# Scan of a selective state-space mixer: one summed in-chunk matrix per head, and another order of exponents on ScalarE

## The chip, the cores and the metric

The kernel runs on one NeuronCore of a Trainium2 chip. The metric is device time in microseconds, the median of repeated runs; beside it stands one profiled execution of the same program. Engines are called PE (TensorE), DVE (VectorE), ACT (ScalarE), POOL (GpSimd) and SP (the queue that issues most transfers).

## The reference, cut to what matters

A block of 512 tokens goes through attention, a state-space mixer and an MLP, and then through a second network (a recurrent layer and latent attention). The change touches the mixer's scan alone. It has 32 heads of 64 features, 4 groups that share B and C (state size 128), chunks of 128 tokens, and runs forwards and backwards:

```
dt  = softplus(dt_raw + dt_bias)            # per token, direction and head
A_cs = cumsum(dt * A) in each chunk
M   = (C @ B.T) * exp(segsum(dt * A))       # lower triangle forwards, upper backwards
y_diag = M @ (x * dt)                       # in-chunk part
y_off  = C * exp(A_cs) @ state before the chunk
y = y_fwd + y_bwd + D * x
out = rms_norm(y * silu(z))
```

Both directions share x, B and C; they differ in dt, A and the triangle.

## The kernel before, in words

Weights arrive in slabs of 128x512 through a ring of four raw buffers. ACT rounds each to its high half (`hi_upto`, L595, the operation on L602), POOL subtracts to make the low half (`low`, L557, the operation on L560), and PE multiplies three products per 128-column block (`split_mm`, L1057). Seven slabs of high and low halves are in flight (`RING`), so the halves of slab n+7 wait until PE has used up slab n. `AHEAD` is 6.

The scan runs over 16 pairs of heads (`for i in range(PAIRS)` in the programs of ACT, PE and DVE; four pairs share a group). There is no planner at run time: every engine's queue is an order written out by hand, and `between(i)` lists which weight tiles PE multiplies inside pair i: the next pair's x tile (`xs`), in some pairs a `B` or `C` tile of the next group, output tiles of the group before (`so`), the next z tile (`z`), in pairs 0, 2 and 15 early gate tiles (`ga`). Pairs 0, 3, 4, 5, 8, 9 and 12 to 15 take six slabs, pair 1 four, pairs 2, 6, 7, 10 and 11 eight.

One pair runs so. PE turns x to tokens (L1188), at a group's start also B, and makes C B^T (L1201); then the xs tile; then the state sums (L1214, L1215); then the other tiles; then the 14 groups of in-chunk and state products into one bank (L1229 forwards in-chunk, L1232 and L1235 from states, L1237 backwards in-chunk) and signals y_done. Each in-chunk product needs M, which PE waits for ahead of them (L1220).

DVE, after y_done, adds D x (L1788) and multiplies by the gate (L1790), then for the next pair scales x four times (L1732: X_state_f and X_state_b with dt times decay, X_f and X_b with dt), makes the low half of the y just gated (L1720), at a group's start masks C B^T with the two triangles (L1740: CB_f, CB_b), multiplies the decays by C (L1744), takes the taps of the next x tile's convolution (L1651, L1658), runs the states (L1751 to L1762), then B or C taps where there are any, and multiplies M by CB_f and CB_b (L1774). Output tiles, the SiLU parts and the z gate follow, and it waits for y.

ACT, after y_done and DVE's gate, rounds y to b_hi (L719) and squares it (L614), then exponentiates the decays of C over 128x2048 (L692), rounds two slabs (L602), and for each direction makes the exponents of M with eight Abs operations over 128x128, each with a per-token bias (L701), and exponentiates them over 128x1024 (L704). The absolute value makes one formula do for both triangles; what lies on the wrong side is bounded and removed by the masks in CB. Only then does it load the next pair's rows of cumulated decays (`load_cs`, L674; 1 MB into `cs_rows`), and it goes on with the convolution's tanh (L643), weight slabs and the z tanh (L653).

POOL makes low halves and, at fixed places in that order, other things: the squares of pair i are added (L514) at the fourth slab after the first slab of `between(i + 1)` (the table `squares`, L517).

## Time and profile before

| | us |
|---|---|
| median of 3 runs | 1671.22 (1670.94 to 1672.29) |
| profiled execution, own time | 1672.88 |
| its span | 1671.0 |
| PE, DVE, POOL, ACT busy | 1605.2, 1029.1, 784.7, 744.9 |

The profile is one execution. A row of a timeline gives start, duration, engine, line, operation, output <- inputs, shape and count, and in brackets the idle time before it with what ended it. The recorded matmuls overlap (they are pipelined), so their pace is read from start to start; a product of fp32 operands leaves two records. DVE's operations overlap by some 0.08 us in the same way, ACT's by some 0.09.

### The profile page before, as it was taken

The page shows a single profiled execution, that of the slowest core. Times are in us where ns is not written, and L with a number is a line of the kernel's source. Part 1 is how long each engine was busy: PE and PEld are TensorE (multiplying, and loading weights), DVE is VectorE, ACT ScalarE, POOL GpSimd, SP SyncE. Part 2 cuts the span into 40 slices and gives each one's busy share as a digit, 9 for nine tenths or more (in the row PEclk, how much of TensorE's full clock was granted, in tenths as well). Part 3 has the DMA queues.
Part 4 walks back from the last instruction along what each step waited for, and adds up shares of the span by engine and source line. Part 5 has one row for each costly group of instructions (what it writes and reads, how often), then busy time and mean ns, then how long its engine had stood idle before and what let it go on. Part 6 is the DMA issues. An engine that isn't in the chain of part 4 may idle for free. (4 is left out here: it accounts for less than half of the span.)

```text
span 1671.0 us, 23864 instructions
## 1 busy us (share of the span) xinstructions
PE 1605.2 (96%) x8328; PEld 1330.6 (80%) x8328; DVE 1029.1 (62%) x1355; ACT 744.9 (45%) x1357; POOL 784.7 (47%) x546
## 2 busy tenths in 40 slices
PE   4899999999999999999999999999999999999997
PEld 4678888888888688888878888888888778877776
DVE  4788898898829878488533221212268875557562
ACT  2365566656624454422334241423457646423322
POOL 1245465555646701055735444444544466333424
PEclk9999999999999999999989999999999999999999
DMA  7243343443432300167613333333332243221202
GB/s 302 74 126 104 120 126 99 124 129 111 115 101 64 84 5 26 51 225 241 208 56 108 95 100 98 92 101 92 97 95 76 86 113 93 75 64 51 62 21 88
DMA packets 76245, 171.30 MB, mean 103 GB/s; under 512 B 8240, under 2 KB 8624, under 8 KB 72816
## 3 DMA queue, kind: packets, MB, share of 16 engines
q1 hardware_dynamic: 68832, 133.09, 27.8%
q10 hardware_dynamic: 7312, 36.83, 6.4%
q8 instruction: 67, 1.10, 0.3%
q14 instruction: 34, 0.28, 0.1%
HBM read 167.67 MB, written 2.23 MB: 102 GB/s over the span
## 5 line engine op out<-in xcount | busy, mean ns | idle before, releaser
L560 POOL TENSOR_TENSOR w_lo<-w_raw,w_hi 128x512 fp32r<-128x512 f32 x457 | 692.9, 1537 | 641.4 <-ACT w_hi L602 640.6
L1059 PE MATMUL bank<-a_hi,w_hi 128*128 128x512 f32 x1040 | 417.1, 401 | 10.9 <-DVE a_lo L1597 6.9
L1061 PE MATMUL bank<-a_hi,w_lo 128*128 128x512 f32 x1040 | 408.6, 393 | 0.0
L1060 PE MATMUL bank<-a_lo,w_hi 128*128 128x512 f32 x1040 | 408.2, 392 | 0.0
L602 ACT ACTIVATE w_hi<-w_raw 128x512 fp32r<-128x512 f32 x457 | 262.4, 620 | 156.2 <-PE bank L1061 129.5
L1059 PEld LDWEIGHTS bank<-a_hi,w_hi 128*128 128x128 f32 x1040 | 197.3, 190 | 58.5 <-issue 10.6
L1059 PE MATMUL bank<-b_hi,w_hi 128*128 128x512 f32 x600 | 236.5, 394 | 2.0 <-DVE gate_silu L2048 2.0
L1061 PE MATMUL bank<-b_hi,w_lo 128*128 128x512 f32 x600 | 234.7, 391 | 0.0
L1060 PE MATMUL bank<-b_lo,w_hi 128*128 128x512 f32 x600 | 234.5, 391 | 0.0
L1061 PEld LDWEIGHTS bank<-a_hi,w_lo 128*128 128x128 f32 x1040 | 197.0, 189 | 42.3
L1060 PEld LDWEIGHTS bank<-a_lo,w_hi 128*128 128x128 f32 x1040 | 197.3, 190 | 41.4 <-issue 1.9
L1059 PEld LDWEIGHTS bank<-b_hi,w_hi 128*128 128x128 f32 x600 | 113.2, 189 | 26.9 <-DVE gate_silu L2048 3.8
L1061 PEld LDWEIGHTS bank<-b_hi,w_lo 128*128 128x128 f32 x600 | 113.2, 189 | 24.1
L1060 PEld LDWEIGHTS bank<-b_lo,w_hi 128*128 128x128 f32 x600 | 113.1, 189 | 23.1
L1981 DVE SCALAR_TENSOR_TENSOR x_stream<-bank,small,x_stream 128x512 f32<-128x512 f32 x32 | 24.0, 751 | 140.4 <-PE bank L1061 140.4
L1974 DVE TENSOR_TENSOR tmp<-tmp 128x512 f32<-128x512 f32 x32 | 23.5, 735 | 119.5 <-ACT tmp L835 119.5
L701 ACT ACTIVATE M<-cs_rows,cs 128x128 f32<-128x128 f32 x256 | 78.0, 388 | 0.0
L1658 DVE SCALAR_TENSOR_TENSOR tmp<-bank,small,tmp 128x510 f32<-128x510 f32 (+1 forms) x96 | 71.9, 749 | 3.4
L514 POOL TENSOR_TENSOR square_sum<-square_sum,sq 128x512 f32<-128x512 f32 x31 | 41.0, 1323 | 65.2 <-ACT sq L614 65.2
L1573 DVE SCALAR_TENSOR_TENSOR ada_acc<-ada_piece,small,ada_acc 128x2048 f32<-128x2048 f32 x21 | 62.2, 2963 | 7.6 <-DMA ada_piece<-ada 6.2
L835 ACT ACTIVATE tmp<-bank 128x512 f32<-128x512 f32 x32 | 19.1, 597 | 99.0 <-PE bank L1061 99.0
L1294 PEld LDWEIGHTS bank<-v_and_ones,probs 128*128 128x128 f32 x512 | 60.2, 192 | 1.9 <-ACT gates_early L647 1.2
(327 smaller groups left out, 2473.7 us busy)
## 6 DMA issues: line engine op xcount, KB each, us to landing
w_raw<-ws SPq DMA_DIRECT2D x457, 256.0 KB, 2.8
cs_rows<-cs_scratch ACTq DMA_DIRECT2D x16, 1024.0 KB, 5.2
ada_piece<-ada ACTq DMA_DIRECT2D x16, 1024.0 KB, 5.6
ada_piece<-ada SPq DMA_DIRECT2D x8, 1024.0 KB, 14.9
x_stream<-x SPq DMA_DIRECT2D x1, 2048.0 KB, 16.1
x_stream<-x ACTq DMA_DIRECT2D x1, 2048.0 KB, 8.4
out<-x_stream SPq DMA_DIRECT2D x8, 256.0 KB, 2.1
rope_table<-rope ACTq DMA_DIRECT2D x1, 512.0 KB, 4.4
```

Of the source, the lines that this page charges most:

```text
L514: nc.gpsimd.tensor_tensor(sq_sum[:, :], first[:, :], sq[n % 2][:, :], ALU.add).then_inc(sq_added, 1)
L560: nc.gpsimd.tensor_tensor(wlo[b][:, :], raw[n % RAW_RING][:, :], r32(whi[b][:, :]), ALU.subtract)\
L602: A(whi[n % RING][:, :], raw[n % RAW_RING][:, :], ACT.Copy).then_inc(hi_done, 1)
L701: a(A(Dm[:, r, w], csB[:, r, w], ACT.Abs, bias=csT[:, c, h:h + 1]))
L1059: mm(out, lh, rh, start=first, stop=False)
L1060: mm(out, lh, rl, start=False, stop=False)
L1061: return mm(out, ll, rh, start=False, stop=last)
L1294: ins = mm(OQ[h % 2][:, i * W:(i + 1) * W], PT[:, c, i * P:(i + 1) * P], vv[:, c, h // 4, :], start=(c == 0 and i == 0), stop=(c == NCH - ...
L1573: V.scalar_tensor_tensor(into[:, :], src[:, :], csl[:, k:k + 1], into[:, :], ALU.mult, ALU.add).then_inc(ada_acc, 1)
L1658: ins = V.scalar_tensor_tensor(out[:, o], src[:, s], cwh[:, j * 24 + i:j * 24 + i + 1], out[:, o], ALU.mult, ALU.add)
L1974: v(V.tensor_tensor(full[:, :], r[:, :], r[:, :], ALU.mult))
L1981: inc_evac(V.scalar_tensor_tensor(xF[:, m, :], gb(name)[:, :], modc[:, 5 * KT + m:5 * KT + m + 1], xF[:, m, :], ALU.mult, ALU.add), name)
```

## The change

The in-chunk parts of both directions are summed before the product with x: M = CB * (M_f + M_b), with dt of each direction moved into the exponent as log dt, so that x itself, by token, is the one stationary operand.

- PE issues the in-chunk product with x once per chunk and head (L1229) and drops L1237.
- ACT makes the exponents of M with 16 Identity operations (bias: log dt minus cumulated decay) in a function `exponents(i)`. It is called once ahead of the scan and then, for the next pair, between the last tile of `between(i)` and the rounding of y; it waits for y_done and for the next pair's rows of cs. Ahead of it the weight slabs up to six past the next pair's first are rounded. After the decays of C, ACT copies x by token from PSUM (X_tok), and exponentiates each half of M once POOL has masked it. The load of the next pair's rows still waits for both exponentials.
- POOL masks the exponents with one affine_select over 128x1024 for each direction (fill -1e30), at the seventh slab after the first of `between(i)`.
- DVE scales x twice instead of four times, copies C B^T once instead of masking it twice, and instead of the two products adds the halves of M and multiplies the sum by CB; both wait for the second exponential.
- Once, ahead of the scan: DVE floors dt, ACT takes its logarithm, DVE subtracts the cumulated decay.

```diff
@@ -324,17 +324,18 @@
                 csB = sb("cs_rows", [P, 4, SEQ])
                 Ex = sb("C_decayed", [P, 4, SEQ])
                 Dm = sb("M", [P, 4, SEQ])
-                XS = [sb(n, [P, NCH, P]) for n in ("X_state_f", "X_state_b", "X_f", "X_b")]
+                XS = [sb(n, [P, NCH, P]) for n in ("X_state_f", "X_state_b", "X_tok")]
                 BF = [sb(f"B_feat{b}", [P, SEQ]) for b in range(2)]
                 CF = [sb(f"C_feat{b}", [P, SEQ]) for b in range(2)]
                 BT = sb("B_tok", [P, NCH, P])
-                CB = [sb(n, [P, SEQ]) for n in ("CB_f", "CB_b")]
+                CB = sb("CB", [P, SEQ])
                 prev = sb("states", [P, 2, 3, P])
                 xsF = [sb(f"x_feat{b}", [P, SEQ]) for b in range(2)]
                 R2 = 2 * N_SSD
                 dtT, csT, aT, wS, decB, dtw = (sb(n, [P, NCH, R2]) for n in ("dt", "cs", "a", "dt_decay", "chunk_decay",
                                                                               "dt_work"))
                 dtx = sb("dt_work2", [P, NCH, R2])
+                lnT, lnCs = dtx, sb("log_dt_minus_cs", [P, NCH, R2])
                 dtF = Dm[0:R2, 1, :]
                 csF = Dm[0:R2, 0, :]
             with Arena():
...
@@ -550,6 +553,19 @@
                 nc.gpsimd.tensor_tensor(t[3][:, :], t[j % 2][:, :], rope1[:, 0, :], ALU.mult).then_inc(rot_step, 1)
                 nc.gpsimd.tensor_tensor(t[2][:, :], t[2][:, :], rope1[:, 1, :], ALU.mult).then_inc(rot_step, 1)
+            def mask_exponents(i):
+                for dd in range(2):
+                    half, sign = Dm[:, 2 * dd:2 * dd + 2, :].rearrange("p r (c l) -> p (r c) l", c=NCH), 1 - 2 * dd
+                    pool.wait_ge(raw_exp, 2 * i + dd + 1)
+                    nc.gpsimd.affine_select(half, half, pattern=[[0, 2 * NCH], [sign, P]], compare_op=ALU.is_ge, fill=-1e30,
+                                            base=0, channel_multiplier=-sign).then_inc(exp_masked, 1)
+            masked_at = {}
+            for i in range(PAIRS):
+                masked_at.setdefault(slab_of(between(i)[0]) + AHEAD + 1, []).append(i)
             turns = {}
             for name in QK:
                 turns.setdefault(slab_of(name) + RING + (QK_AT[name] <= KVT), []).append(name)
@@ -561,10 +577,12 @@
                     .then_inc(lo_done, 1)
             fill_at = slab_of(("so", N_GROUPS - 1, KT - 1))
-            stops = sorted({0, fill_at, *turns, *squares, *heads, N_SLABS} - {n for n in (*turns, *squares) if n > N_SLABS})
+            stops = sorted({0, fill_at, *turns, *squares, *heads, *masked_at, N_SLABS} - {n for n in (*turns, *squares) if n > N_SLABS})
             for s, end in zip(stops, stops[1:]):
                 for name in turns.get(s, ()):
                     rotate(name)
+                for i in masked_at.get(s, ()):
+                    mask_exponents(i)
                 for norm, k in squares.get(s, ()):
                     add_square(norm, k)
                 for h in heads.get(s, ()):
@@ -662,6 +680,8 @@
             A(lt[:, RT:2 * RT], lt[:, 0:RT], ACT.Exp).then_inc(lam_l, 1)
             conv_act(("B", 0))
             hi_upto(slab_of(("C", 0)) + AHEAD)
+            act.wait_ge(dt_floor, 1)
+            A(lnT[:, :, :], lnT[:, :, :], ACT.Ln).then_inc(ln_ready, 1)
             act.wait_ge(cs_done, 1)
             A(csF, YP[0:R2, :], ACT.Copy).then_inc(cs_sb, 1)
             A(decB[:, :, :], STF[:, 0:NCH * R2], ACT.Exp).then_inc(decb, 1)
@@ -681,6 +701,24 @@
             conv_act(("xs", 0))
             z_act(0)
+            def exponents(i):
+                act.wait_ge(csb_in, 16 * (i + 1))
+                if i:
+                    act.wait_ge(y_done, i)
+                else:
+                    act.wait_ge(lncs_ready, 1)
+                for r in range(4):
+                    h = (r // 2) * N_SSD + 2 * i + r % 2
+                    for c in range(NCH):
+                        w = slice(c * P, (c + 1) * P)
+                        ins = A(Dm[:, r, w], csB[:, r, w], ACT.Identity, bias=lnCs[:, c, h:h + 1])
+                    if r % 2:
+                        ins.then_inc(raw_exp, 1)
+            hi_upto(slab_of(between(0)[0]) + AHEAD)
+            exponents(0)
             for i in range(PAIRS):
                 g = i // PPG
                 if i % PPG == 0:
@@ -692,16 +730,11 @@
                 A(Ex[:, :, :], csB[:, :, :], ACT.Exp).then_inc(e_ready, 1)
                 if between(i):
                     hi_upto(slab_of(between(i)[0]) + AHEAD)
-                for r in range(4):
-                    h = (r // 2) * N_SSD + 2 * i + r % 2
-                    for c in range(NCH):
-                        w = slice(c * P, (c + 1) * P)
-
-
-                        a(A(Dm[:, r, w], csB[:, r, w], ACT.Abs, bias=csT[:, c, h:h + 1]))
-                    if r % 2:
-                        a.settle()
-                        A(Dm[:, r - 1:r + 1, :], Dm[:, r - 1:r + 1, :], ACT.Exp, scale=-1.0).then_inc(ed_ready, 1)
+                act.wait_ge(xs_sc, i + 1)
+                A(XS[2][:, :, :], XT[:, :], ACT.Copy).then_inc(x_kept, 1)
+                for dd in range(2):
+                    act.wait_ge(exp_masked, 2 * i + dd + 1)
+                    A(Dm[:, 2 * dd:2 * dd + 2, :], Dm[:, 2 * dd:2 * dd + 2, :], ACT.Exp).then_inc(ed_ready, 1)
                 if i + 1 < PAIRS:
                     act.wait_ge(e_ready, i + 1)
                     act.wait_ge(ed_ready, 2 * (i + 1))
@@ -715,6 +748,9 @@
                         hi_upto(slab_of(name) + AHEAD)
                     else:
                         conv_act(name)
+                if i + 1 < PAIRS:
+                    hi_upto(slab_of(between(i + 1)[0]) + AHEAD)
+                    exponents(i + 1)
                 act.wait_ge(yz_ready, i + 1)
                 A(bH[:, i % KT, :], t_yz[i % 2], ACT.Copy, scale=w05[:, i:i + 1]).then_inc(hiB, 1)
                 square("ssd", i, t_yz[i % 2], 0.5)
@@ -1184,6 +1220,7 @@
                 pe.wait_ge(conv_done, CONV_AT[("xs", i)] + 1)
                 if i:
                     pe.wait_ge(xs_sc, i)
+                    pe.wait_ge(x_kept, i)
                 for c in range(NCH):
                     ins = nc.tensor.transpose(XT[:, c * P:(c + 1) * P], xsF[i % 2][:, c * P:(c + 1) * P], ident)
                 ins.then_inc(xt_done, 1)
@@ -1207,7 +1244,7 @@
                 pe.wait_ge(xs_sc, i + 1)
                 pe.wait_ge(bt_ev, g + 1)
-                pe.wait_ge(cb_ev, 2 * (g + 1))
+                pe.wait_ge(cb_ev, g + 1)
                 if i:
                     pe.wait_ge(rec_done, i)
                 for c in range(NCH - 1):
@@ -1218,6 +1255,7 @@
                     mixer_tile(name)
                 pe.wait_ge(m_ready, 2 * (i + 1))
+                pe.wait_ge(x_kept, i + 1)
                 pe.wait_ge(ce_ready, i + 1)
                 pe.wait_ge(rec_done, i + 1)
                 if i:
@@ -1229,12 +1267,10 @@
                         mm(YP[hp, w], XS[2][:, c, hp], Dm[:, hh, w], start=True, stop=False)
                     if c:
                         for hh, hp in enumerate(halves):
-                            mm(YP[hp, w], prev[:, 0, c - 1, hp], Ex[:, hh, w], start=False, stop=False)
+                            ins = mm(YP[hp, w], prev[:, 0, c - 1, hp], Ex[:, hh, w], start=False, stop=(c == NCH - 1))
                     if c < NCH - 1:
                         for hh, hp in enumerate(halves):
-                            mm(YP[hp, w], prev[:, 1, c, hp], Ex[:, 2 + hh, w], start=False, stop=False)
-                    for hh, hp in enumerate(halves):
-                        ins = mm(YP[hp, w], XS[3][:, c, hp], Dm[:, 2 + hh, w], start=False, stop=True)
+                            ins = mm(YP[hp, w], prev[:, 1, c, hp], Ex[:, 2 + hh, w], start=False, stop=True)
                 ins.then_inc(y_done, 1)
             pe.wait_ge(nfull, KT)
             for m in range(KT):
@@ -1686,6 +1722,7 @@
             log1p(dtw[:, :, :], decB[:, :, :], dtx[:, :, :], wS[:, :, :])
             v(V.scalar_tensor_tensor(dtT[:, :, :], dtT[:, :, :], 0.0, wS[:, :, :], ALU.max, ALU.add))
             v.settle()
+            V.tensor_scalar(lnT[:, :, :], dtT[:, :, :], 1e-37, None, ALU.max).then_inc(dt_floor, 1)
             ve.wait_ge(sp_e, 2)
             V.scalar_tensor_tensor(aT[:, :, :], dtT[:, :, :], -1.0, tbc[:, None, R2:2 * R2].broadcast_to([P, NCH, R2]),
                                    ALU.mult, ALU.mult).then_inc(a_ready, 1)
@@ -1696,6 +1733,8 @@
             ve.wait_ge(cs_done, 1)
             v(V.tensor_scalar(csT[:, :, :], STB[:, 0:NCH * R2], -1.0, None, ALU.mult))
             v.settle()
+            ve.wait_ge(ln_ready, 1)
+            V.tensor_tensor(lnCs[:, :, :], csT[:, :, :], lnT[:, :, :], ALU.add).then_inc(lncs_ready, 1)
             ve.wait_ge(decb, 1)
             V.tensor_tensor(dtw[:, :, :], STF[:, 0:NCH * R2].rearrange("p (c r) -> p c r", c=NCH), csT[:, :, :],
                             ALU.add).then_inc(tot_e, 1)
@@ -1727,7 +1766,7 @@
                 if i:
                     ve.wait_ge(y_done, i)
                 xt = XT[:, :].rearrange("p (c h d) -> p c h d", c=NCH, h=2)
-                for n, (buf, tab, dd) in enumerate(((XS[0], wS, 0), (XS[1], wS, 1), (XS[2], dtT, 0), (XS[3], dtT, 1))):
+                for n, (buf, tab, dd) in enumerate(((XS[0], wS, 0), (XS[1], wS, 1))):
                     h0 = dd * N_SSD + 2 * i
                     ins = V.tensor_tensor(buf[:, :, :].rearrange("p c (h d) -> p c h d", h=2), xt,
                                           tab[:, :, h0:h0 + 2, None].broadcast_to([P, NCH, 2, HD]), ALU.mult)
@@ -1736,10 +1775,7 @@
                     gated_low(i - 1)
                 if pg == 0:
                     ve.wait_ge(cb_done, g + 1)
-                    for buf, tri in zip(CB, (trif, trib)):
-                        V.tensor_tensor(buf[:, :].rearrange("p (c l) -> p c l", c=NCH),
-                                        STF[:, :].rearrange("p (c l) -> p c l", c=NCH),
-                                        tri[:, None, :].broadcast_to([P, NCH, P]), ALU.mult).then_inc(cb_ev, 1)
+                    V.tensor_copy(CB[:, :], STF[:, :]).then_inc(cb_ev, 1)
                 ve.wait_ge(e_ready, i + 1)
                 V.tensor_tensor(Ex[:, :, :], Ex[:, :, :], CF[g % 2][:, None, :].broadcast_to([P, 4, SEQ]), ALU.mult)\
                     .then_inc(ce_ready, 1)
@@ -1768,11 +1804,12 @@
                 for name in names:
                     if name[0] in ("B", "C"):
                         conv_taps(name)
-                ve.wait_ge(cb_ev, 2 * (g + 1))
-                for dd in range(2):
-                    ve.wait_ge(ed_ready, 2 * i + dd + 1)
-                    V.tensor_tensor(Dm[:, 2 * dd:2 * dd + 2, :], Dm[:, 2 * dd:2 * dd + 2, :],
-                                    CB[dd][:, None, :].broadcast_to([P, 2, SEQ]), ALU.mult).then_inc(m_ready, 1)
+                ve.wait_ge(cb_ev, g + 1)
+                ve.wait_ge(ed_ready, 2 * (i + 1))
+                V.tensor_tensor(Dm[:, 0:2, :], Dm[:, 0:2, :], Dm[:, 2:4, :], ALU.add).then_inc(m_ready, 1)
+                ve.wait_ge(m_ready, 2 * i + 1)
+                V.tensor_tensor(Dm[:, 0:2, :], Dm[:, 0:2, :], CB[:, None, :].broadcast_to([P, 2, SEQ]), ALU.mult)\
+                    .then_inc(m_ready, 1)
                 for name in names:
                     if name[0] == "so":
                         so_evac(name)
```

## Rows read from the trace of the kernel before

**Rows 1.** The page's first part: busy time, share of the span, instructions.
```profile
PE 1605.2 (96%) x8328; PEld 1330.6 (80%) x8328; DVE 1029.1 (62%) x1355; ACT 744.9 (45%) x1357; POOL 784.7 (47%) x546
```

**Rows 2.** Timeline of PE: in-chunk products of pairs 8, 9 and 10.
```profile
300.87 0.44 PE L1229 MATMUL bank<-M,X_f 128*64 128x128 f32 x4
...
303.76 0.39 PE L1237 MATMUL bank<-M,X_b 128*64 128x128 f32 x4
...
322.41 0.44 PE L1229 MATMUL bank<-M,X_f 128*64 128x128 f32 x4
...
349.45 0.44 PE L1229 MATMUL bank<-M,X_f 128*64 128x128 f32 x4
```

**Rows 3.** Waits of PE in the scan: us in total, times, longest.
```profile
PE bank L1229 <- DVE M L1774: 4.3, 2, 2.4
```

**Rows 4.** Timeline of DVE around pair 9; the first row is of pair 1.
```profile
115.08 2.29 DVE L1744 TENSOR_TENSOR C_decayed<-C_decayed,C_feat 128x2048 f32<-128x2048 f32 x1
...
281.36 0.75 DVE L1788 SCALAR_TENSOR_TENSOR x_feat<-x_feat,params,bank 128x512 f32<-128x512 f32 x1 [1.90 <-PE bank L1237]
...
304.19 0.75 DVE L1788 SCALAR_TENSOR_TENSOR x_feat<-x_feat,params,bank 128x512 f32<-128x512 f32 x1 [1.90 <-PE bank L1237]
...
307.98 0.89 DVE L1720 SCALAR_TENSOR_TENSOR b_lo<-x_feat,small,b_hi 128x512 fp32r<-128x512 f32 x1
308.79 3.39 DVE L1744 TENSOR_TENSOR C_decayed<-C_decayed,C_feat 128x2048 f32<-128x2048 f32 x1
312.10 0.80 DVE L1651 TENSOR_SCALAR tmp<-bank,small 128x512 f32<-128x512 f32 x1
...
315.96 0.28 DVE L1751 COPY states<-bank 128x128 f32<-128x128 f32 x1
...
318.14 1.22 DVE L1774 TENSOR_TENSOR M<-M,CB_f 128x1024 f32<-128x1024 f32 x1
...
325.73 0.75 DVE L1788 SCALAR_TENSOR_TENSOR x_feat<-x_feat,params,bank 128x512 f32<-128x512 f32 x1 [1.75 <-PE bank L1237]
```

**Rows 5.** Timeline of PE: in-chunk products of pairs 1 and 3.
```profile
125.74 0.44 PE L1229 MATMUL bank<-M,X_f 128*64 128x128 f32 x4 [2.41 <-DVE M L1774]
...
130.23 0.45 PE L1237 MATMUL bank<-M,X_b 128*64 128x128 f32 x4
...
177.93 0.53 PE L1229 MATMUL bank<-M,X_f 128*64 128x128 f32 x4 [1.93 <-DVE M L1774]
```

**Rows 6.** Windows: stretch, its length, busy PE PEld DVE ACT POOL, PEclk, DMA, GB/s.
```profile
125.00:130.00 5.00, 4.26 (x50) 4.26 (x52) 1.88 (x3) 0.68 (x2) 2.42 (x1) 0.69 0.61 200
...
1305.00:1307.00 2.00, 0.36 (x2) 0.26 (x2) 1.93 (x4) 2.00 (x4) 1.72 (x2) 1.00 0.21 24
```

**Rows 7.** Groups of instructions: the backward in-chunk products (busy us, mean ns).
```profile
L1237 PE MATMUL bank<-M,X_b 128*64 128x128 f32 x256 | 26.0, 282 | 0.0
```

**Rows 8.** Timeline of ACT in pair 9.
```profile
305.70 0.72 ACT L719 ACTIVATE b_hi<-x_feat,small 128x512 fp32r<-128x512 f32 x1 [4.13 <-DVE x_feat L1790]
...
306.85 1.90 ACT L692 ACTIVATE C_decayed<-cs_rows 128x2048 f32<-128x2048 f32 x1
...
309.70 2.44 ACT L701 ACTIVATE M<-cs_rows,cs 128x128 f32<-128x128 f32 x8
312.17 1.06 ACT L704 ACTIVATE M<-M 128x1024 f32<-128x1024 f32 x1
```

**Rows 9.** Timeline of POOL in pair 9.
```profile
307.02 1.30 POOL L514 TENSOR_TENSOR square_sum<-square_sum,sq 128x512 f32<-128x512 f32 x1 [5.24 <-ACT sq L614]
308.28 6.32 POOL L560 TENSOR_TENSOR w_lo<-w_raw,w_hi 128x512 fp32r<-128x512 f32 x3
```

**Rows 10.** POOL's low halves (duration ns min/median/max); memsets (busy us, mean ns).
```profile
L560 POOL TENSOR_TENSOR w_lo<-w_raw,w_hi x457: 1259/1297/3437, 35.6 to 1646.0; 128x512 fp32r<-128x512 f32 x153
...
L499 POOL MEMSET k_hi<- 1x512 f32 x4 | 2.1, 519 | 0.2
```

**Rows 11.** The loads of cs_rows: us from issue to landing.
```profile
DMA to landing us min/median/max: 5.1/5.2/6.3
```

More of the change, by code:

```diff
@@ L412, in build @@
         wdec, decb = sem("decay_state"), sem("decay_chunk")
+        dt_floor, ln_ready, lncs_ready, raw_exp, exp_masked, x_kept = (sem(n) for n in (
+            "dt_floor", "log_dt", "log_dt_minus_cs", "exponents", "exponents_masked", "x_by_token"))
         csb_in, e_ready, ed_ready = sem("cs_in"), sem("C_decay"), sem("M_exp")
```

## The prediction

> **What bounds the kernel now.** The page comes first: TensorE (PE) is busy 96% of the span, DVE 62%, ScalarE (ACT) 45%, GpSimd (POOL) 47% [rows 1]. That is an average over stages, and the change lies in the scan alone (16 passes of one pair of heads each), so PE's timeline there is read next. The in-chunk products of a pair come back to back: 14 groups of four records from 300.87 to 303.76, 0.22 us apart, with no wait before them [rows 2]. The list of waits says the same: in the whole scan PE waited for M twice, 4.3 us in sum [rows 3]. So PE sets the pace and DVE follows with small waits: 1.90 us before it reads y [rows 4]. But the lead is thin. M is finished (two products from 318.14) less than 2 us before PE begins on it at 322.41, and in pairs 1 and 3 it was late, by 2.41 and 1.93 us [rows 5]. There the products then ran at half the clock: in pair 1 they took from 125.74 to 130.23, 4.5 us where 2.9 is the rule, and the granted clock of that stretch is 0.69, between the levels of 2.4 and 1.2 GHz [rows 5, 6]. A wait of about 1.64 us later in the kernel left it at 1.00 [rows 6].
>
> **What goes from PE.** The backward in-chunk products go, four groups of 14 per pair, 256 records in all [rows 7]. 4 x 0.22 = 0.87 us per pair, 16 pairs: 13.9 us. That is all there is to win, and it is won only where M is still in time. DVE loses two scalings of X (0.6 us each) and, at a group's start, one of two maskings of CB; its two products into M become one sum and one product of the same shapes, 1.22 us each when undisturbed [rows 4].
>
> **What comes.** I count from DVE's start on y, 304.19 in the pair shown [rows 4], and write +t. Before, ACT rounds y to b_hi and squares it (305.70), exponentiates the decays of C (306.85 to 308.75, +4.6), and then makes the exponents of M [rows 8].
> - ACT: 16 Identity operations now stand first. Eight of the old Abs of that shape took 2.44 us [rows 8], so they hold ACT from +0.0 to +4.9. The rounding and the square take 1.15 us from start to start: square at +6.1, decays of C ready at +7.95 instead of +4.6. Queued behind the 16 are b_hi, the square, the decays and all weight rounding.
> - POOL: its queue of this pair is the square's sum, three low halves of weights, and only then the new masks, because the squares stand at the slab's fourth place and the masks at its seventh. The sum started at 307.02 because the square came then; now it starts at +6.2 and the first low half at +7.45 [rows 9].
> - DVE: its low half of y waits for b_hi until +5.6 and the product with the decays until +8.0. That product took 3.39 us beside POOL's low halves and 2.29 us alone [rows 4]; it ended 3.9 us after the first low half began (308.28 to 312.18) [rows 4, 9]. By the same order it ends at +11.35, where before it was +8.0. The convolution (312.10 to 315.96, 3.86 us) and the states (to 318.14, 2.18 us) follow unchanged, to +17.3 [rows 4].
> - POOL again: after that product two low halves took 2.4 us (312.18 to 314.60), so the masks begin at +13.8 and end at +13.8 + 2T, T being the time of one affine_select over 128x1024. No row shows one. A memset of 512 columns takes 0.519 us, a tensor_tensor of 512 columns 1.297 us (median) [rows 10]: 1.04 and 2.59 us for 1024. The new operation reads one operand where these read none and two; between ends so far apart I take the geometric mean, T = 1.6 us.
> - ACT: the copy of X stands ready early. The second exponential (1.06 us [rows 8]) follows the second mask: +17.0 + 1.1 = +18.1.
> - DVE: sum and product, 2 x 1.22 us and the wait between them, 2.5 us: M at +20.6.
>
> PE reaches the products at +18.2 in such a pair (322.41), at +19.5 in the first pair of a group (300.87 after 281.36), at +23.7 where a B or C tile is added (349.45 after 325.73) [rows 2, 4].
>
> The Trainium skill, "GPSIMD Engine Reference", section "Engine selection", says that one-input operations there run at roughly line rate. By its clock of 1.2 GHz that is an estimate of 0.9 us for 1024 columns, below even the memset's row, and the sum would be that of the second rival. No run here shows an affine_select yet.
>
> **The sum.**
> - Pairs 5, 9, 13, 14, 15: PE waits 20.6 - 18.2 = 2.4 us, gains 0.87, and, the wait being in the class of 1.93 and 2.41 us, loses about 1.4 us to half clock (1.6 us for 14 groups in pair 1 [rows 5]; ten groups now). 5 x 2.95 = +14.7.
> - Pairs 4, 8, 12: wait 1.1, gain 0.87. The rows of cs for the next pair are loaded only after the second exponential and land 5.2 us later [rows 11], +23.4, where y is done at about +23.0; the next exponents wait for them: +0.4. 3 x 0.7 = +2.
> - Pairs 1 and 3, already late: the product with C's decays ends 3.4 us later, so M does; less 0.87: 2 x 2.6 = +5.2.
> - Pairs 0, 2, 6, 7, 10, 11: M is there at +17.3 + 3.86 + 2.5 = +23.7, just in time (pair 0 has no earlier pair): 6 x -0.87 = -5.2.
>
> Together +16.7 us. Costed at nothing: the logarithm and its table loads ahead of the scan, where ACT waits for DVE's taps of B, and the sum lnCs on DVE, under a wait for PE; without that cover they would cost a few us, once (an estimate). The profiled execution took 1672.88 us (span 1671.0); it would be 1689.6. The median shown, 1671.22, lies 1.7 us below, and 1688 is what I predict for it. A measurement of this kernel tells about 0.2% (3.3 us) from no change.
>
> **The rivals.**
> - **Faster: the decays of C start unhindered and the masks are short.** If DVE's product does not have to wait for a low half, it ends at +8.0 + 2.3 = +10.3, M is there at +18.8, and PE waits 0.6 where it gains 0.87. The point is M at +19.1 (18.2 + 0.87): earlier is a gain. Then five pairs give -1.4, pairs 4, 8, 12 -2.6, pairs 1 and 3 +3.0, the six others -5.2: -6 us, 1665. If no M is late at all, -13.9, 1657. For it: the product took 2.29 us where POOL was quiet [rows 4]. Against: POOL's first low half and C's decays now come ready within 0.5 us of each other.
> - **No change: the masks at a memset's price.** With T = 1.04 the exponentials are done at +17.0, before the states; DVE alone sets M at +19.8. PE waits 1.6 us, as short as the wait that left the clock up: 5 x 0.7 - 3 x 0.6 + 5.2 - 5.2 = +1.9, 1673. This is where the rule of line rate leads.
> - **Much slower: the masks at tensor_tensor's price.** T = 2.59: masks end at +19.0, M at +22.6; 5 x 4.9 + 3 x 3.6 = +35.5, 1707. The low halves behind the masks then also come late for the eighth slab of the long pairs, some 1 us each, and a still slower select adds 3.2 us per 1.6 us of T in at least eight pairs.
>
> **How the numbers follow.** The forecast (T from 1.2 to 2.3 us, +6 to +30 us) gets 0.46, much slower 0.20, no change 0.14, faster 0.20. So faster by over 0.2% has 0.20, slower 0.68 (of the no-change case a little falls there), within 0.2% 0.12. The range goes from 1663, which takes in the faster case but not the full 13.9, to 1712, which takes in the price of tensor_tensor and a little of the late low halves. The likeliest case's own range is 1677 to 1701.
>
> **What the changed profile would show.** PE's waits for M (sum and product now, on DVE) in eight or more pairs, 1 to 2.5 us each, with 10 groups per pair, 0.22 us apart or 0.43 where the clock has fallen; ACT's 16 Identity operations right after y, b_hi five us later; POOL's square sum after +6 and the masks behind three low halves, at about +14; DVE's product with the decays ending near +11.4. I am wrong if the select takes well under 1.2 us, if the masks run before the low halves, if DVE's product does not wait for POOL, or if M is ready before +19.1 in the pairs without a B or C tile.

## The result and the profile after

The changed kernel takes 1726.83 us (median of 5 runs, 1723.34 to 1729.93) against 1671.22 (1669.63 to 1675.66) for the kernel before, on the same chip: ratio 1.0325, interval 1.0302 to 1.0347. It is slower by 55.6 us, where 17 were forecast, and above the range. The profiled execution took 1723.69 us; its span of 1721.9 is 50.9 us longer than before, and DVE's last reading of y in the scan comes 51.3 us later (519.07 for 467.73). So the whole loss lies in the scan.

First the page's busy line (answers to [rows 1]), the waits of PE in the scan, 85 to 530 us (to [rows 3]: us in total, times, longest), and POOL's groups (busy us, mean ns). Lines are those of the changed kernel: L1095 is the first of the three products of a weight tile, L1694 the convolution's taps, L1811 the product that finishes M, L562 the mask.

```profile
PE 1610.8 (94%) x8072; PEld 1325.9 (77%) x8072; DVE 1001.6 (58%) x1321; ACT 756.0 (44%) x1376; POOL 802.9 (47%) x578
```

```profile
PE bank L1095 <- DVE tmp L1694: 28.3, 11, 5.0
PE bank L1267 <- DVE M L1811: 14.9, 3, 7.4
PE bank L1095 <- ACT gates_early L665: 5.1, 1, 5.1
```

```profile
L562 POOL TENSOR_SCALAR_AFFINE_SELECT M<-M 128x1024 f32<-128x1024 f32 x32 | 34.2, 1088 | 2.2 <-ACT M L716 2.2
```

PE's wait for M, on which the forecast turned, came in pairs 0, 1 and 3 only. The new wait is another: a weight tile (L1095) waits for a PSUM bank until DVE's taps (L1694) have read it. Pair 9 shows how it comes about. The next fence is the timeline of the changed kernel from DVE's start on y (326.72) to its next one (354.37): ACT, POOL, DVE, PE in turn (to [rows 2, 4, 8, 9]).

```profile
327.04 0.63 ACT L620 ACTIVATE w_hi<-w_raw 128x512 fp32r<-128x512 f32 x1 [2.07 <-DMA w_raw<-ws]
328.84 0.63 ACT L620 ACTIVATE w_hi<-w_raw 128x512 fp32r<-128x512 f32 x1 [1.17 <-DMA w_raw<-ws]
329.38 4.77 ACT L716 ACTIVATE M<-cs_rows,log_dt_minus_cs 128x128 f32<-128x128 f32 x16
334.06 0.71 ACT L755 ACTIVATE b_hi<-x_feat,small 128x512 fp32r<-128x512 f32 x1
335.19 1.91 ACT L730 ACTIVATE C_decayed<-cs_rows 128x2048 f32<-128x2048 f32 x1
343.53 2.10 ACT L737 ACTIVATE M<-M 128x1024 f32<-128x1024 f32 x2 [5.95 <-POOL M L562]
...
335.36 1.34 POOL L517 TENSOR_TENSOR square_sum<-square_sum,sq 128x512 f32<-128x512 f32 x1 [8.10 <-ACT sq L632]
336.67 5.78 POOL L576 TENSOR_TENSOR w_lo<-w_raw,w_hi 128x512 fp32r<-128x512 f32 x3
342.41 2.13 POOL L562 TENSOR_SCALAR_AFFINE_SELECT M<-M 128x1024 f32<-128x1024 f32 x2
...
326.72 0.75 DVE L1825 SCALAR_TENSOR_TENSOR x_feat<-x_feat,params,bank 128x512 f32<-128x512 f32 x1 [1.03 <-PE bank L1270]
...
337.13 2.97 DVE L1780 TENSOR_TENSOR C_decayed<-C_decayed,C_feat 128x2048 f32<-128x2048 f32 x1 [1.58 <-ACT C_decayed L730]
340.03 0.80 DVE L1687 TENSOR_SCALAR tmp<-bank,small 128x512 f32<-128x512 f32 x1
340.86 3.10 DVE L1694 SCALAR_TENSOR_TENSOR tmp<-bank,small,tmp 128x510 f32<-128x510 f32 x4
...
347.31 1.23 DVE L1811 TENSOR_TENSOR M<-M,CB 128x1024 f32<-128x1024 f32 x1
...
354.37 0.75 DVE L1825 SCALAR_TENSOR_TENSOR x_feat<-x_feat,params,bank 128x512 f32<-128x512 f32 x1 [1.03 <-PE bank L1270]
...
344.02 0.80 PE L1095 MATMUL bank<-a_hi,w_hi 128*128 128x512 f32 x1 [4.46 <-DVE tmp L1694]
344.61 0.63 PE L1096 MATMUL bank<-a_lo,w_hi 128*128 128x512 f32 x1
345.04 0.63 PE L1097 MATMUL bank<-a_hi,w_lo 128*128 128x512 f32 x1
...
349.08 0.39 PE L1095 MATMUL bank<-a_hi,w_hi 128*128 128x512 f32 x1
349.31 0.40 PE L1096 MATMUL bank<-a_lo,w_hi 128*128 128x512 f32 x1
...
351.92 0.44 PE L1267 MATMUL bank<-M,X_tok 128*64 128x128 f32 x4
```

Read it as a chain, with +t from 326.72. The exponents begin at +2.7, since two weight slabs ahead of them in ACT's queue waited for their transfers. The decays of C come behind them (+8.5 instead of +2.7 before), DVE's product with them ends at +13.4, and only then do the taps of the pair's x tile run, to +17.2. That tile lies in one of three banks, and the pair's last weight tile takes the same bank: PE stands still for 4.46 us until the taps are done. M, ready at 348.5, is then 3.4 us early for 351.92.

The second half of the loss is the clock. After the wait PE's matmuls start 0.43 us apart (344.61, 345.04), from 349.08 on 0.23 us. The windows show the granted clock for these stretches (length, busy PE, PEld, DVE, ACT, POOL, PEclk, DMA, GB/s): 0.52, near the level of 1.2 GHz, then 1.00, the level of 2.4.

```profile
344.00:349.00 5.00, 4.98 (x12) 3.94 (x13) 4.89 (x13) 4.34 (x7) 2.10 (x2) 0.52 0.55 195
349.00:354.00 5.00, 5.00 (x52) 4.20 (x52) 2.02 (x4) 1.11 (x2) 3.72 (x3) 1.00 0.54 168
```

Ten steps of 0.43 instead of 0.23 are 2.0 us: pair 9 is 6.1 us longer, of which 4.46 waited, 2.0 at half clock, less the 0.87 gained; 0.5 is not accounted for. Pairs 5, 13 and 14 go like it.

In pairs 6, 7, 10 and 11, with eight, the wait (2.5 to 3.0 us) comes later: the tile that waits begins at about +18, and its bank is that of the pair's added B or C tile, whose taps DVE takes only behind the states. DVE and PE in pair 6, first before (y at 227.32), then after (242.22):

```profile
242.10 3.11 DVE L1658 SCALAR_TENSOR_TENSOR tmp<-bank,small,tmp 128x510 f32<-128x510 f32 x4
...
245.45 0.40 PE L1059 MATMUL bank<-a_hi,w_hi 128*128 128x512 f32 x1
```

```profile
260.77 3.10 DVE L1694 SCALAR_TENSOR_TENSOR tmp<-bank,small,tmp 128x510 f32<-128x510 f32 x4
...
263.93 0.80 PE L1095 MATMUL bank<-a_hi,w_hi 128*128 128x512 f32 x1 [3.00 <-DVE tmp L1694]
```

Before, these taps ended at +17.9 and the tile began at +18.1, 0.2 us behind them; after, they ended at +21.7. Pair 15 has no next x tile: there a gate tile waits 5.07 us until ACT has copied an earlier gate tile out of the same bank (the third row), and ACT had stood 5.99 us for POOL's masks.

Over the scan PE waits 48.3 us in the three rows where it had waited 4.3: +44. Eleven of its waits are of 2.15 us or more; at 2.0 us each, the price in pair 9, that is an estimate of 22, less some 3 that two waits cost before (1.6 each): +19. With -13.9 for the products left out, the sum is +49 of the 51.3 found.

### The profile page after: what moved, and what is told of

The parts are those of the page before. It is cut to its first block and busy times, and to the rows that moved or that the text cites. A ratio compares the mean times of both kernels' runs of the same rounds, so it can differ in the third digit from the quotient of the medians.

```text
span 1721.9 us, 23417 instructions
## 1 busy us (share of the span) xinstructions
PE 1610.8 (94%) x8072; PEld 1325.9 (77%) x8072; DVE 1001.6 (58%) x1321; ACT 756.0 (44%) x1376; POOL 802.9 (47%) x578
## 5 line engine op out<-in xcount | busy, mean ns | idle before, releaser
L576 POOL TENSOR_TENSOR w_lo<-w_raw,w_hi 128x512 fp32r<-128x512 f32 x457 | 676.9, 1502 | 619.3 <-ACT w_hi L620 618.6
L1095 PE MATMUL bank<-a_hi,w_hi 128*128 128x512 f32 x1040 | 425.3, 409 | 44.3 <-DVE tmp L1694 28.3
L1096 PE MATMUL bank<-a_lo,w_hi 128*128 128x512 f32 x1040 | 413.8, 398 | 0.0
L1097 PE MATMUL bank<-a_hi,w_lo 128*128 128x512 f32 x1040 | 413.3, 397 | 0.0
L1095 PEld LDWEIGHTS bank<-a_hi,w_hi 128*128 128x128 f32 x1040 | 201.1, 193 | 97.4 <-DVE tmp L1694 32.9
L1095 PE MATMUL bank<-b_hi,w_hi 128*128 128x512 f32 x600 | 236.5, 394 | 2.1 <-DVE gate_silu L2085 2.0
L1097 PEld LDWEIGHTS bank<-a_hi,w_lo 128*128 128x128 f32 x1040 | 200.6, 193 | 44.1
L1096 PEld LDWEIGHTS bank<-a_lo,w_hi 128*128 128x128 f32 x1040 | 201.3, 194 | 42.5 <-issue 1.9
L1095 PEld LDWEIGHTS bank<-b_hi,w_hi 128*128 128x128 f32 x600 | 113.0, 188 | 27.6 <-DVE gate_silu L2085 3.6
L716 ACT ACTIVATE M<-cs_rows,log_dt_minus_cs 128x128 f32<-128x128 f32 x256 | 76.6, 387 | 12.6 <-PE bank L1270 12.6
L1694 DVE SCALAR_TENSOR_TENSOR tmp<-bank,small,tmp 128x510 f32<-128x510 f32 (+1 forms) x96 | 71.9, 749 | 3.4
L737 ACT ACTIVATE M<-M 128x1024 f32<-128x1024 f32 x32 | 33.4, 1058 | 82.5 <-POOL M L562 82.5
```

What stands on the lines that cost most here:

```text
L576: nc.gpsimd.tensor_tensor(wlo[b][:, :], raw[n % RAW_RING][:, :], r32(whi[b][:, :]), ALU.subtract)\
L716: ins = A(Dm[:, r, w], csB[:, r, w], ACT.Identity, bias=lnCs[:, c, h:h + 1])
L737: A(Dm[:, 2 * dd:2 * dd + 2, :], Dm[:, 2 * dd:2 * dd + 2, :], ACT.Exp).then_inc(ed_ready, 1)
L1095: mm(out, lh, rh, start=first, stop=False)
L1096: mm(out, lh, rl, start=False, stop=False)
L1097: return mm(out, ll, rh, start=False, stop=last)
```

## The experiments

The theory was: the order on ACT is the loss, paid at the bank that DVE's taps free, and the new scan by itself gains. Rivals: the masks on POOL are too late; the new scan itself is slower; y's rounding is late. Times stand beside the kernel before on the same chip.

**Order or scan: two kernels, one with each part alone.** The new scan with the exponents back behind the decays of C and the weight slabs:

```diff
-            hi_upto(slab_of(between(0)[0]) + AHEAD)
-            exponents(0)
             for i in range(PAIRS):
...
                     hi_upto(slab_of(between(i)[0]) + AHEAD)
+                exponents(i)
                 act.wait_ge(xs_sc, i + 1)
...
-                if i + 1 < PAIRS:
-                    hi_upto(slab_of(between(i + 1)[0]) + AHEAD)
-                    exponents(i + 1)
                 act.wait_ge(yz_ready, i + 1)
```

> The changed kernel with the next pair's 16 exponents put back behind the rounding of y, its square and the decays of C; all else as changed. Theory 1 (the order is the cost: C's decays come late, DVE's convolution taps come late, and PE's last tile of a pair waits for the PSUM bank that these taps free): the waits of PE for DVE tmp go from 28 us to about nothing, and the 13.9 us of dropped products appear, less a few us in pairs 1 and 3: 1655 to 1672. Theory 2 (the new parts cost it, in any order: masks on POOL, ACT standing behind them, the later load of the cs rows): at least half of the 55 us stays, 1695 or more.

Measured: 1662.96 us, ratio 0.993 (0.9905 to 0.9956): faster than both kernels. The old scan with the new order (its 16 Abs of the next pair directly behind y):

```diff
...
+                if i + 1 < PAIRS:
+                    hi_upto(slab_of(between(i + 1)[0]) + AHEAD)
+                    exponents(i + 1)
                 act.wait_ge(yz_ready, i + 1)
```

> The kernel before, with only the order on ScalarE changed: the next pair's 16 Abs operations directly behind y, ahead of the rounding of y and the decays of C; both exponentials stay where they were. Theory 1 (order): the old scan becomes slower by 35 to 70 us, 1706 to 1741, with PE waiting at the last tile for DVE tmp. Theory 2 (the new parts): within 10 us of the kernel before, 1661 to 1681.

Measured: 1713.38 us, 1.0252 (1.0234 to 1.027). So the order costs some 43 us in the old scan (1713.38 - 1670.78) and some 64 in the new (1726.83 - 1662.96), and the new scan alone gains 7.8 by the medians, 11.7 by the ratio. In the old scan with the new order PE waits for the taps (17.4 us in 8 waits) and for M (16.1 in 9), without any mask on POOL. PE's waits in the kernel with the decays first:

```profile
PE bank L1263 <- DVE M L1807: 4.5, 2, 2.5
PE bank L1091 <- ACT gates_early L665: 1.2, 1, 1.2
```

No wait for the taps is left; that for M stays in pairs 1 and 3, as before ([rows 5]). The last reading of y comes at 453.44, 14.3 us ahead of the kernel before: all of the 13.9. The profiled span keeps 9.8 of them. Behind the scan PE is busy 4.2 us longer on the same number of products, in stretches where the granted clock fell and the kernel before had 1.00 (0.86 from 1444 to 1468 us); two of the five runs took 1656.5 us.

**Which wait takes the time: four attempts to loosen one.** A fourth bank in the ring of the scan's tiles (the last group's output tiles keep the old ring, and waits on PE guard the bank's other users); the masks four slabs after the first of the pair, ahead of the square; both; and the taps ahead of DVE's product with the decays:

```diff
-    _ring = (0, 1, 7) if _name[0] in MIXER or ...
+        (0, 1, 7, 2) if _name[0] in MIXER or ...
```

```diff
-                masked_at.setdefault(slab_of(between(i)[0]) + AHEAD + 1, []).append(i)
+                masked_at.setdefault(slab_of(between(i)[0]) + 4, []).append(i)
```

```diff
-                ve.wait_ge(e_ready, i + 1)
-                V.tensor_tensor(Ex[:, :, :], Ex[:, :, :], CF[g % 2]...
                 names = between(i)
...
                     conv_taps(names.pop(0))
+                ve.wait_ge(e_ready, i + 1)
+                V.tensor_tensor(Ex[:, :, :], Ex[:, :, :], CF[g % 2]...
```

> The changed kernel with a fourth PSUM bank in the ring of the scan's tiles (the bank of the norm statistics, idle in the scan), so that a pair's last tile does not take the bank of its x tile. Theory 1 (bank held by late taps): PE's waits at tiles for DVE tmp, 28 us in 11 waits, go, and what is left is a smaller wait for M: 1697 to 1712. Theory 2 (M is late anyway, by masks and by DVE): the wait moves from the tile to the products whole, less than 8 us gained: 1719 or more.

> The changed kernel with POOL's masks at the fourth slab, ahead of the square's sum and of three low halves, instead of the seventh. Theory 1: PE's waits at tiles stay (the taps are behind C's decays, not behind the masks); ACT gets to the weights earlier: 1712 to 1728. Theory 2, the step of the forecast (M waits for masks behind low halves): ACT's 82 us of waiting for POOL go and with them most of the loss: 1700 or less.

> The changed kernel with both the fourth PSUM bank and the early masks. Alone these gave about 14 and 18 us. If bank and masks are separate costs, they add: 1690 to 1700, and what is left over the reordered kernel (1663) is the late decays of C on DVE's chain to M. If they are one wait that moves (PE waits for M where it no longer waits for the bank), the two give little more than one: 1704 or more.

> The changed kernel with DVE's convolution taps of the next x tile ahead of its product with the decays of C; ScalarE's order is as changed. Theory 1 (the bank): the taps no longer stand behind the late decays, PE's waits at tiles for DVE tmp go to under 3 us, and what is left is a wait for M, as with the fourth bank: 1695 to 1715. Rival (the taps are late by something else, the x tile or a weight): the waits for DVE tmp stay and the time does not move by more than 5 us.

Measured: fourth bank 1713.23 us (1.0247, 1.023 to 1.0264), masks early 1709.13 (1.0227, 1.021 to 1.0244), both 1705.5 (1.0188, 1.0168 to 1.0209), taps first 1715.75 (1.0248, 1.0231 to 1.0265). By the ratios they give back 13, 16, 23 and 13 of the change's 54 us: none most of it, and the first two do not add up in the third (13 and 16 against 23, at the edge of what these runs tell apart). The fourth bank and the early masks each came out between their two expectations: the bank just above the range for a loss at the bank, the masks 3 us below the theory's range and 9 above the rival's 1700. With the fourth bank, and then with the early masks as well, PE's first wait is:

```profile
PE bank L1271 <- DVE M L1815: 34.7, 11, 7.4
```

```profile
PE bank L1271 <- DVE M L1815: 35.5, 12, 8.1
```

The waits for the bank (28.3 and 5.1 us) are gone from the list, and those for M have grown from 14.9 to 34.7 us. It is one lateness, met at whichever of the two places PE comes to first. Nor do the masks alone set M: with the early masks ACT no longer stands for them at all (82.5 us in the change), and M still comes at +21.0 in pair 9, from DVE's queue behind the late decays. With the taps first the split is 23.8 us for M, 13.4 for the taps and 7.8 in the gate tile of pair 15; of the 13.4, 11.0 lie in the four pairs with eight slabs, where the edit leaves the B or C tile's taps in their place. Of the last two expectations, that of 1704 or more for both together held; the taps' came out just above its upper edge, and its small waits did not come.

**What must not be late.** Three more places for the 16 exponents. Behind b_hi and the square, but ahead of C's decays; directly behind y with the weight slabs no longer ahead of them; and half of them directly behind y, the other half behind C's decays:

```diff
...
+                if i:
+                    hi_upto(slab_of(between(i)[0]) + AHEAD)
+                    exponents(i)
                 if i % PPG == 0:
...
                 A(Ex[:, :, :], csB[:, :, :], ACT.Exp).then_inc(e_ready, 1)
...
-                if i + 1 < PAIRS:
-                    hi_upto(slab_of(between(i + 1)[0]) + AHEAD)
-                    exponents(i + 1)
                 act.wait_ge(yz_ready, i + 1)
```

```diff
                 if i + 1 < PAIRS:
-                    hi_upto(slab_of(between(i + 1)[0]) + AHEAD)
                     exponents(i + 1)
```

```diff
...
+                exponents(i, (2, 3) if i else (0, 1, 2, 3))
                 act.wait_ge(xs_sc, i + 1)
...
-                    hi_upto(slab_of(between(i + 1)[0]) + AHEAD)
-                    exponents(i + 1)
+                    exponents(i + 1, (0, 1))
```

> The changed kernel with the next pair's exponents behind the rounding of y and its square, but still ahead of the decays of C. Theory 1a (what is late and costs is C's decays themselves): DVE's product with them, the taps and the bank stay late, PE's waits for DVE tmp stay near 25 us; POOL's square comes early, so the masks and weights do too, as far as the early masks showed: 1700 to 1715. Theory 1b (it is the late square and the late low half of y, which stand ahead of the product on DVE and of the low halves on POOL): most of the loss goes, 1690 or less.

> The changed kernel with the two weight slabs rounded behind the decays of C (as in the kernel before) instead of ahead of the exponents; the exponents still stand directly behind y. In the changed kernel they began 2.7 us after y in the profiled pair 9 because these slabs had not landed. Theory 1 (a late weight ahead of the exponents adds to the loss in pairs 5, 9, 13 and a few others): 8 to 20 us faster than the changed kernel, 1707 to 1719. Rival (the exponents are late in few pairs only, and the weights then come later instead): within 5 us of it, 1722 to 1732.

> The order of decays_first, but with half of the next pair's Identity operations (8 of 16) directly behind this pair's y and the other half behind C's decays and the weight slabs. C's decays come some 8 x 0.30 = 2.4 us later than in decays_first. Theory (what the order costs is paid at the bank that the x tile's taps free, by the time that C's decays are late): in a plain pair the product with C's decays and the taps behind it move by about 2.4 us, some 1 us of that is slack before TensorE's last tile of the pair asks for the bank, so 1 to 2 us per pair in 10 to 13 pairs: 1675 to 1695 us, and the waits for tmp come back with 0.5 to 2 us each. Rival (only the full sixteen with the weights ahead of C's decays cost; half of them find cover): within 5 us of decays_first (1663) and no wait for tmp in TensorE's list.

Measured: rounding first 1731.82 us (1.0341, 1.0314 to 1.0369); exponents before the weights 1711.15 (1.0215, 1.0195 to 1.0235); eight first 1666.25 (0.9967, 0.9954 to 0.998).

With y's rounding back in its old place nothing is won, so its lateness cannot be the main cost (C's decays begin here at +8.4 to +8.9 in the pairs behind the first, where in the change they began at +5.9 to +9.0). Both expectations missed: that of 1700 to 1715 us had the place of the wait, PE at the taps' bank, but 33.2 us of it instead of 25 and a time 17 us above. DVE then waits for the decays themselves (us in total, times, longest):

```profile
DVE C_decayed L1780 <- ACT C_decayed L733: 111.0, 16, 7.0
```

This kernel and the one with the decays first differ in one thing, on which side of C's decays the slabs and exponents stand: 69 us.

The exponents before the weights came out as the theory had it (1707 to 1719). Eight first came near the rival (3.3 us from the decays first by the medians, some 6 by the ratios, on two chips), with no wait for the taps in the list, and not at 1675 to 1695. The theory's step from cause to price can stand, because the dose was smaller than I had reckoned, as the timelines of the two kernels show; ACT and DVE, first with the decays first (y read at 295.13), then with eight first (297.34):

```profile
296.64 0.72 ACT L751 ACTIVATE b_hi<-x_feat,small 128x512 fp32r<-128x512 f32 x1 [3.26 <-DVE x_feat L1823]
297.79 1.90 ACT L728 ACTIVATE C_decayed<-cs_rows 128x2048 f32<-128x2048 f32 x1
300.63 4.78 ACT L716 ACTIVATE M<-cs_rows,log_dt_minus_cs 128x128 f32<-128x128 f32 x16
...
299.72 3.30 DVE L1776 TENSOR_TENSOR C_decayed<-C_decayed,C_feat 128x2048 f32<-128x2048 f32 x1 [1.26 <-ACT C_decayed L728]
303.78 3.10 DVE L1690 SCALAR_TENSOR_TENSOR tmp<-bank,small,tmp 128x510 f32<-128x510 f32 x4
```

```profile
297.39 2.45 ACT L716 ACTIVATE M<-cs_rows,log_dt_minus_cs 128x128 f32<-128x128 f32 x8 [1.81 <-PE bank L1268]
299.76 0.71 ACT L753 ACTIVATE b_hi<-x_feat,small 128x512 fp32r<-128x512 f32 x1
300.89 1.90 ACT L728 ACTIVATE C_decayed<-cs_rows 128x2048 f32<-128x2048 f32 x1
...
302.82 2.98 DVE L1778 TENSOR_TENSOR C_decayed<-C_decayed,C_feat 128x2048 f32<-128x2048 f32 x1 [1.57 <-ACT C_decayed L728]
306.56 3.10 DVE L1692 SCALAR_TENSOR_TENSOR tmp<-bank,small,tmp 128x510 f32<-128x510 f32 x4
310.02 0.39 PE L1093 MATMUL bank<-a_hi,w_hi 128*128 128x512 f32 x1
```

ACT stands idle for 3.26 us ahead of b_hi while DVE gates y; most of the eight exponents run there. C's decays are late by 0.9 us, not 2.4, and the taps still end at +12.3, just ahead of the tile that wants their bank (310.02, +12.7), so it starts without a wait. With the exponents before the weights the taps pass that point:

```profile
330.64 3.10 DVE L1693 SCALAR_TENSOR_TENSOR tmp<-bank,small,tmp 128x510 f32<-128x510 f32 x4
333.79 0.50 PE L1094 MATMUL bank<-a_hi,w_hi 128*128 128x512 f32 x1 [1.88 <-DVE tmp L1693]
334.13 0.48 PE L1095 MATMUL bank<-a_lo,w_hi 128*128 128x512 f32 x1
334.41 0.63 PE L1096 MATMUL bank<-a_hi,w_lo 128*128 128x512 f32 x1
```

Pair 9 of the four kernels, counted from y:

| | C's decays start | taps end | PE waits | pair takes, us |
|---|---|---|---|---|
| decays first | +2.7 | +11.8 | 0 | 20.66 |
| eight first | +3.6 | +12.3 | 0 | 20.66 |
| exponents before weights | +5.9 | +14.7 | 1.88 | 24.43 |
| the change | +8.5 | +17.2 | 4.46 | 27.65 |

The tile stands at +12.7 in the kernels that do not wait. Up to there lateness is free in this pair; beyond it costs its full length and, in these two kernels, some 2 us more of clock. In the pairs with eight slabs only 0.2 us is free, and there eight first does pay: 26.5 us for the 26.1 of the decays first.

**Does the best kernel want the bank?** The decays first, with the fourth bank as above.

> decays_first with a fourth PSUM bank in the ring of the scan's tiles. Theory: in decays_first no wait of TensorE for a bank is left, so a further bank has nothing to give: 1659 to 1667 us, the waits for M in pairs 1 and 3 (4.5 us together) stay. Rival (the ring still holds TensorE in stretches too short to be listed, or the bank lets tiles of pairs 1 and 3 run ahead): 2 to 5 us faster than decays_first, and the waits for M grow or go.

Measured: 1660.27 us, 0.9927 (0.9912 to 0.9941), against 0.993 (0.9905 to 0.9956) without it: no difference that these runs can tell, as the theory had it (by the medians, on two chips, it would be the 2.7 us of the rival). Both beat the kernel before by some 0.7%. The waits for M in pairs 1 and 3 (4.5 us) stay; nothing was tried on them.

## Why the prediction was wrong

The direction was right, for the cause the forecast named first: the exponents hold up C's decays. The size was three times too small. By its steps:

- **The gain of 0.87 us per pair: right.** With the decays first, pair 9 takes 20.66 us for 21.54, and the long pairs 26.11 for 27.04.
- **The step that failed: "PE reaches the products at +18.2", and the wait taken only from M.** PE has an earlier appointment with the same DVE queue. My own times put the taps' end at +11.35 + 3.86 = +15.2; the tile that needs their bank started at +12.7 in the trace of before (the row below, PE's timeline), and the taps ended at 11.9, with 0.8 us to spare. I followed what the late product does to M and not what else is freed behind it. Set against the +15.2, this gives a wait of 2.5 us. In the pairs with eight slabs, which I had put down as gains, it is the B or C tile's bank: my own +17.3 + 3.86 put its taps' end at +21.2, some 3 us behind the tile at +18.1, and PE waited 2.5 to 3.0. In the scan PE waited 28.3 us for these banks, a term that my sum does not have, and 14.9 for M.

```profile
316.88 0.39 PE L1059 MATMUL bank<-a_hi,w_hi 128*128 128x512 f32 x1
```

- **"Exponents hold ACT from +0.0": early by 2.7 us in pair 9.** I had read the slabs called ahead of them as costing nothing; they wait for their transfers (24.7 us in 23 waits in the scan). With the slabs out of the way, C's decays are ready at +7.8 and the product ends at +10.8, close to the +7.95 and +11.35 that I gave. Even so that kernel is slower by 2.15%, twice the forecast, with 18.5 us of waits for the taps' bank: the missing term was enough to break it.
- **T = 1.6 us for a mask: mis-sized, it is 1.09.** The low price, that of the memset's row, was the true one. The Trainium skill, "GPSIMD Engine Reference", section "Engine selection", pointed there with line rate for one operand (0.9 us by my estimate); the trace has 0.2 us more. The time of 1673 that hung on it did not come, as the masks were not what PE waited for in most pairs.
- **M at +20.6, by way of the masks: it came at +21.8 in pair 9,** with a later start and shorter masks, and by DVE's queue: the exponentials were done at +18.9, the states only at +19.4. PE reached the products at +25.2, so M set nothing there. With the fourth bank PE does meet it (the row below): 4.27 us where I had 2.4, with C's decays beginning at +9.3, and 34.7 us in the scan. So this term was too small as well, and taking the bank away leaves a loss of 2.47%. What M costs with neither the bank nor the slabs in the way was not run.

```profile
344.37 0.48 PE L1271 MATMUL bank<-M,X_tok 128*64 128x128 f32 x4 [4.27 <-DVE M L1815]
```

- **Half clock after a wait: the mechanism right, the price 2.0 us instead of 1.4** (the 1.6 us of pair 1, taken for ten groups instead of 14, is only 1.1), and paid in nine pairs beyond 1 and 3 rather than five.
- **The preparation, costed at nothing:** PE's first x tile turns at 88.38 instead of 87.57 for the kernel before: 0.8 us.

By pairs, from one reading of y to the next:

| pairs | forecast, us | measured, us |
|---|---|---|
| 5, 9, 13, 14, 15 | +14.7 | +26.8 |
| 4, 8, 12 | +2 | 0.0 |
| 1, 3 | +5.2 | +7.6 |
| 6, 7, 10, 11 (eight slabs) | -3.5 | +14.9 |
| 0, 2 | -1.7 | +1.9 |
| sum | +16.7 | +51.3 |

Just over half of what was missed lies in the four pairs with eight slabs (18.4 of 34.6), a third in the first row (12.1). Of the rivals, "much slower" had a time nearer to the result, by a cause (long masks) that did not occur. In pairs 4, 8 and 12, where a group starts and PE has more to do before the tile, it waits 0.5 us. Pair 2, without a wait, wins nothing, at least in part because it begins while the clock is still down from the wait in pair 1 (granted 0.50 from 131.4 to 136.0 us, 0.70 from 136 to 138).

## What to carry to other kernels

When an operation is made late, follow its engine's queue behind it and note everything that is released there, buffers and PSUM banks as well as results; the nearest use sets the price, and in pair 9 it lay 5.5 us ahead of the one I looked at. Work moved to the front of a queue is free only as far as it fits into that engine's own idle time there (eight operations in 3.26 us) and the slack behind it (0.8 us in a pair with six slabs, 0.2 with eight). A wait that can move to a second place is shown by loosening the first: if the same microseconds come up at the other, mend the cause instead.

## What the hardware showed

A wait of PE of 1.88 us was followed by some 3.4 us of matmuls 0.43 us apart (from 334.41 with the exponents before the weights), one of 4.46 us by 4.2 (344.61 to 348.86). So a short wait can cost about twice itself: beside a pair without one, 24.43 - 20.66 - 1.88 leaves 1.9 us for the clock. It does not always: in the same execution, waits of 2.47 us in pair 6 (to 257.61) and 2.48 in pair 7 (to 286.50), both ended by taps, were followed by granted clocks of 1.00 and 0.57, and the pairs took 28.87 and 30.50 us.

```profile
257.00:262.00 5.00, 4.39 (x19) 3.65 (x20) 4.97 (x6) 2.94 (x5) 3.69 (x3) 1.00 0.53 147
286.00:290.00 4.00, 3.50 (x8) 2.80 (x9) 3.97 (x6) 2.63 (x5) 2.67 (x3) 0.57 0.57 176
```

One affine_select on POOL over 128x1024 in float32 takes 1.088 us, less than one subtraction of two operands over half the columns ([rows 10], 1.297).
